# Identity products into unread PSUM columns ahead of three waits in each state step of an RWKV-7 layer kernel

## The chip, the cores and the metric

The kernel runs on one NeuronCore of a Trainium2 chip. The metric is device time in microseconds (us) from launch to end, as a median over runs of the same program. One NeuronCore has a matrix engine (TensorE, here PE), a vector engine (VectorE, DVE), a scalar engine (ScalarE, ACT), GpSimd (POOL) and a queue engine that mostly starts DMAs (SyncE, SP). Each engine executes its own instructions in the order in which they were written; they meet through semaphores.

## The reference, cut to what matters

One trunk layer is computed for 128 context tokens and 512 latent tokens. Its first half projects the tokens and mixes them along time, partly by a recurrence with a matrix state per head (8 heads of 64, two directions), partly by a convolution; its second half is a mixture of experts. The change touches the recurrence only:

```python
def step(state, inp):
    r_t, k_t, v_t, w_t, kk_t, b_t = inp
    sa = jnp.einsum('bhvk,bhk->bhv', state, -kk_t)
    state = (state * w_t[:, :, None, :] + sa[..., None] * b_t[:, :, None, :]
             + v_t[..., None] * k_t[:, :, None, :])
    return state, jnp.einsum('bhvk,bhk->bhv', state, r_t)
...
s_final, ys = lax.scan(step, s0.astype(jnp.float32), seq)
```

## The kernel before, in words

The kernel has three parts: a front (modulation, input projection, first 350 us), the mixing (350 to about 715 us), and output projection, routing and experts behind it. The change is in the mixing, in the function `pe_mix`.

The recurrence is computed in chunks of 64 tokens. The work is cut into five units. Units 0 to 3 are the latent tokens, one direction and two pairs of heads each (`NU` is 5); each has 8 chunks in a row, so 8 state steps. Unit 4 is the context, with 2 wide steps. In the texts "step 3" is the step with index 3 of its unit, and X3, T3, S3, Y3 are its parts:

- X multiplies the chunk's keys by the state (line 1270, banks 6 and 7); DVE adds a prepared term and takes the result to memory (line 1113).
- T multiplies by the inverse of the chunk's triangular matrix (line 1279, banks 6 and 7); ACT takes it (line 906).
- S forms the update of the state (line 1288, bank 5); DVE adds it to the decayed state (line 1129), and the next X waits for that.
- Y forms the chunk's output (lines 1302 and 1306, bank 4); DVE adds it up (line 1146).

Each of X, T and S has four small matmuls here, of 64 columns. All data is float32, and the trace shows each float32 matmul as two passes, so four matmuls are "x8" there.

Between these parts, in the same program order, stands the preparation of the next unit: shifted inputs (DVE line 972), two low-rank products (PE line 1184), norms (PE line 1193), the chunk's Gram matrices (PE line 1206, taken by DVE line 1032), transposes (PE line 1218), a product `mv` (PE line 1228), and the inversion of the triangular matrices. The inversion is a long series of small vector operations (DVE lines 1079 and 1081), then a trip through DRAM, a copy by ACT (line 885), and three groups of 32 by 32 matmuls, `place` (line 1247), `merge_y` (line 1250) and `merge_z` (line 1253), whose results DVE copies (lines 1089 and 1096). DVE line 1014 starts the operands of the unit after the next, and waits for the last Y of the unit before.

What stands where is decided by a table of places, `PLACES`, with a number for each event and each engine: `order(engine)` sorts the events by them. In unit after unit the same sequence comes out on PE: T7 stands between `place` and `merge_y`, S7 and Y7 between `merge_y` and `merge_z`, and X0 of the next unit behind `merge_z`; `mv` stands between T3 and S3, and the low-rank products between X4 and T4 and between T4 and S4.

`ident` is the 128 by 128 identity, which lies in memory from the start. X writes at most columns 0 to 127 of banks 6 and 7 in units 0 to 3, and S the same columns of bank 5.

## Time and profile before

| what | value |
|---|---|
| median of 3 runs | 1291.16 us (1287.79 to 1291.67) |
| profiled execution, its own time | 1286.99 us |
| its span, first to last instruction | 1285.2 us |
| PE busy | 926.1 us (72%), 5951 matmul passes |
| PE weight loads | 586.7 us (46%) |
| DVE busy | 613.1 us (48%) |
| ACT busy | 294.1 us (23%) |
| POOL busy | 77.4 us (6%) |
| mean granted clock of TensorE | 0.793 |

The granted clock is the share of 2.4 GHz that TensorE was given: it stands at 1.0 (2.4 GHz) or at 0.5 (1.2 GHz), and a mean between them is a mixture in time. "Busy" of PE goes by modelled ends, which reach a little over the start of the next instruction. The stretches that follow are in microseconds from the start of the span. The page of the profile has a chain of the work that ended last; this chain stops short of the mixing (its first piece stands at 737 us), so the mixing has to be read from waits and from the order of instructions in time.

### The profile page before, as it was taken

The numbers are of one execution on the slowest core, as the hardware profiler recorded it, in microseconds if no ns is written. First come the engines' busy times: TensorE is split into PE (matmuls) and PEld (weight loads), VectorE is DVE, ScalarE is ACT, GpSimd is POOL, SyncE is SP. The second block draws the span as 40 slices with busy tenths as digits, with TensorE's granted clock in tenths as the row PEclk, the third lists the DMA queues.
The fourth block names the chain that finished last, engine by engine and source line by source line (L and its number), as shares of the span: only waits on it lengthen the run. The fifth ranks groups of instructions, "written<-read, shape, count | busy, mean of one in ns | idle before, by whom it ended". The sixth has DMA issues, their size and how long they took to land. (4 is left out here: it accounts for less than half of the span.)

```text
span 1285.2 us, 15475 instructions
## 1 busy us (share of the span) xinstructions
PE 926.1 (72%) x5951; PEld 586.7 (46%) x5951; DVE 613.1 (48%) x1278; ACT 294.1 (23%) x499; POOL 77.4 (6%) x60
## 2 busy tenths in 40 slices
PE   1699988989388677886767667996266999596700
PEld 1365555667265564775657433554222444242300
DVE  2317999364668678677762333243721111021134
ACT  2230000322614335084111343010011111010002
POOL 0000000000010010100100000000010111011031
PEclk9999998989675585665655878986578999798955
DMA  9845512101110111001113380101469999899443
GB/s 332 300 162 209 201 44 70 60 17 26 17 26 1 18 26 17 8 19 17 26 39 130 109 343 1 66 36 46 194 248 397 400 420 419 343 392 379 168 158 147
DMA packets 72743, 193.76 MB, mean 151 GB/s; under 512 B 42309, under 2 KB 42815, under 8 KB 58463
## 3 DMA queue, kind: packets, MB, share of 16 engines
q1 hardware_dynamic: 64416, 174.19, 36.3%
q0 software_dynamic: 5472, 10.53, 2.2%
q10 hardware_dynamic: 2783, 8.06, 1.7%
q8 instruction: 47, 0.77, 0.2%
q14 instruction: 25, 0.20, 0.0%
HBM read 181.80 MB, written 19.34 MB: 157 GB/s over the span
## 5 line engine op out<-in xcount | busy, mean ns | idle before, releaser
L544 PE MATMUL bank<-arena 128*128 128x320 f32 x704 | 200.7, 445 | 14.3 <-DVE arena L436 6.1
L544 PEld LDWEIGHTS bank<-arena 128*128 128x128 f32 x704 | 135.2, 194 | 81.4 <-issue 29.8
L2028 PE MATMUL bank<-arena 128*64 128x512 f32 (+2 forms) x528 | 132.0, 665 | 35.3 <-DMA arena<-in_expert_w_up 34.3
L944 DVE SCALAR_TENSOR_TENSOR arena<-arena 128x655 f32<-128x655 f32 x116 | 104.6, 902 | 4.6 <-DVE arena L944 0.2
L2028 PEld LDWEIGHTS bank<-arena 128*64 128x64 f32 (+2 forms) x528 | 46.4, 151 | 119.3 <-issue 117.9
L1473 PE MATMUL bank<-arena 128*128 128x512 f32 x160 | 77.0, 644 | 11.6 <-issue 11.6
L2108 DVE TENSOR_TENSOR arena<-arena,bank 128x256 f32<-128x256 f32 x17 | 7.2, 422 | 162.9 <-ACT arena L2082 162.9
L2050 PE MATMUL bank<-arena 128*64 128x512 f32 (+2 forms) x264 | 62.4, 599 | 9.9 <-DVE arena L2111 9.9
L906 ACT ACTIVATE arena<-bank 64x128 f32<-64x128 f32 (+1 forms) x68 | 19.9, 293 | 175.2 <-PE bank L1279 173.8
L1473 PEld LDWEIGHTS bank<-arena 128*128 128x128 f32 x160 | 32.8, 208 | 53.1 <-issue 53.1
L1270 PE MATMUL bank<-arena 64*64 64x64 f32 x320 | 25.5, 301 | 42.6 <-DVE arena L1129 34.9
L1279 PE MATMUL bank<-arena 64*64 64x64 f32 x320 | 37.7, 288 | 14.3 <-DVE arena L1113 14.3
L1279 PEld LDWEIGHTS bank<-arena 64*64 64x64 f32 x320 | 31.8, 193 | 28.6 <-DVE arena L1113 17.3
L1157 POOL TENSOR_TENSOR arena<-arena 128x2048 f32<-128x2048 f32 x5 | 18.0, 3608 | 439.2 <-PE bank L1206 439.2
L1081 DVE TENSOR_TENSOR arena<-arena 128x56 f32<-128x56 f32 (+22 forms) x155 | 40.7, 263 | 5.3
L1079 DVE TENSOR_TENSOR arena<-arena 128x56 f32<-128x56 f32 (+22 forms) x155 | 40.5, 262 | 5.3
L1270 PEld LDWEIGHTS bank<-arena 64*64 64x64 f32 x320 | 19.4, 197 | 47.0 <-DVE arena L1129 37.9
L2082 ACT ACTIVATE arena<-bank 128x256 f32<-128x256 f32 x17 | 6.6, 386 | 144.6 <-PE bank L2028 144.6
L2050 PEld LDWEIGHTS bank<-arena 128*64 128x64 f32 (+2 forms) x264 | 20.3, 138 | 40.6 <-issue 27.4
L2101 DVE TENSOR_SCALAR arena<-bank,arena 128x512 f32<-128x512 f32 x17 | 12.8, 751 | 53.6 <-PE bank L2050 53.6
L1247 PE MATMUL bank<-arena 32*32 32x32 f32 x320 | 18.1, 236 | 26.8 <-ACT arena L885 26.8
L1206 PE MATMUL bank<-arena 64*128 64x128 f32 x320 | 31.8, 361 | 7.4 <-issue 4.4
(317 smaller groups left out, 1426.3 us busy)
## 6 DMA issues: line engine op xcount, KB each, us to landing
arena<-in_expert_w_gate SPq DMA_DIRECT2D x33, 1024.0 KB, 14.7
arena<-in_expert_w_up SPq DMA_DIRECT2D x33, 1024.0 KB, 16.9
arena<-in_expert_w_down SPq DMA_DIRECT2D x33, 1024.0 KB, 18.3
arena<-in_ada_w SPq DMA_DIRECT2D x12, 2048.0 KB, 11.0
arena<-in_w_in SPq DMA_DIRECT2D x22, 512.0 KB, 3.7
arena<-expert_rows SPq DMA_DIRECT2D x10, 512.0 KB, 8.2
arena<-in_x_sample SPq DMA_DIRECT2D x8, 512.0 KB, 7.5
arena<-in_w_out SPq DMA_DIRECT2D x1, 4096.0 KB, 15.0
```

Source lines behind the costliest of these rows:

```text
L544: mm = nc.tensor.matmul(psum[4 + 2 * (n % 2) + half][:, 0:HALF], wring[:, n % NWIN, k], hT[:, k, half * HALF:(half + 1) * HALF], start=(k ...
L906: ins_ = nc.scalar.activation(SAV[b][0:64, i::steps(u), C * h:C * h + C], psum[6 + h][0:64, 0:n * C].rearrange("p (n c) -> p n c", c=C), A ...
L944: chain(nc.vector.scalar_tensor_tensor(acc, src, w, acc, ALU.mult, ALU.add))
L1079: chain(nc.vector.tensor_tensor(tmp, UL[:, 0:t, t:t + 1].broadcast_to(w), WI[:, t:t + 1, j0:16].broadcast_to(w), ALU.mult))
L1081: ins_ = nc.vector.tensor_tensor(WI[:, 0:t, j0:16], WI[:, 0:t, j0:16], tmp, ALU.add)
L1206: mm = nc.tensor.matmul(psum[BANK[f"g{q + h}"]][:, n * P:(n + 1) * P], BK[r, gc_, :], AR[b][r, gc_, :], start=True, stop=True)
L1247: mm = nc.tensor.matmul(bank[lo, c], GM[b][lo, p_, 0:32], ident[lo, 0:32], start=True, stop=True)
L1270: mm = nc.tensor.matmul(psum[6 + h][0:64, k * C:(k + 1) * C], AR[b][r, gc_, 0:C], ST[r, i % 2, k, :], start=True, stop=True)
L1279: mm = nc.tensor.matmul(psum[6 + h][0:64, k * C:(k + 1) * C], GM[b][0:64, GC * h + gc_, 0:C], XS[0:64, at:at + C], start=True, stop=True)
L1473: mm = nc.tensor.matmul(psum[2 * (i % 2) + n][:, :], lhs, wout[:, c, n * 512:(n + 1) * 512], start=(c == 0), stop=(c == 7))
L2028: mm = nc.tensor.matmul(psum[2 + n % 2][r, :], xeT[:, n % 2, c, r], gu[:, :, c, :], start=(c == 0), stop=(c == KD - 1))
L2050: mm = nc.tensor.matmul(psum[5 + h][r, :], hidT[:, n % 2, c, r], wd[:, c, h * 512:(h + 1) * 512], start=(c == 0), stop=(c == 1))
```

## The change

In units 0 to 3, PE multiplies the identity by itself: four times before it waits for the state in front of X (not in the very first step), three times before it waits in front of T, and three times before it waits in front of S. The results go to columns 256 to 383 of bank 6 (ahead of X) or bank 5 (ahead of T and S), and nothing reads them. Ahead of the four in front of X stands a wait for the copy of the previous T, which stood a few instructions later before. No other engine's program changes.

```diff
+        def extra_work(bank, at, n):
+
+            for _ in range(n):
+                nc.tensor.matmul(psum[bank][:, at:at + P], ident, ident, start=True, stop=True)
+
         def pe_mix():
...
+                    if g and u < NU - 1:
+                        pe.wait_ge(s_SAS, g)
+                        extra_work(6, 256, 4)
                     pe.wait_ge(s_ST, g + u + 1)
...
                 elif ev == "T":
                     g = step_at(u, i)
+                    if u < NU - 1:
+                        extra_work(5, 256, 3)
                     pe.wait_ge(s_XS, g + 1)
...
                 elif ev == "S":
                     g = step_at(u, i)
+                    if u < NU - 1:
+                        extra_work(5, 256, 3)
                     pe.wait_ge(s_SAS, g + 1)
```

On PE at the change of units, before (T7 is line 1279, X0 of the next unit line 1270; a float32 matmul is one row entry here):

```order
L1247 MATMUL bank<-arena 32x32 x32
L1279 MATMUL bank<-arena 64x64 x4
L1250 MATMUL bank<-arena 32x32 x32
L1288 MATMUL bank<-arena 64x64 x4
L1302 MATMUL bank<-arena 64x64 x4
L1306 MATMUL bank<-arena 64x64 x4
L1253 MATMUL bank<-arena 32x32 x32
L1270 MATMUL bank<-arena 64x64 x4
```

The same place now (line 1163 is `extra_work`; the old lines 1247, 1279, 1250, 1288, 1253 and 1270 are 1252, 1289, 1255, 1300, 1258 and 1278):

```order
L1252 MATMUL bank<-arena 32x32 x32
L1163 MATMUL bank<-arena 128x128 x3
L1289 MATMUL bank<-arena 64x64 x4
L1255 MATMUL bank<-arena 32x32 x32
L1163 MATMUL bank<-arena 128x128 x3
L1300 MATMUL bank<-arena 64x64 x4
L1314 MATMUL bank<-arena 64x64 x4
L1318 MATMUL bank<-arena 64x64 x4
L1258 MATMUL bank<-arena 32x32 x32
L1163 MATMUL bank<-arena 128x128 x4
L1278 MATMUL bank<-arena 64x64 x4
```

Three identity products now stand between `place` and T7, three between `merge_y` and S7, and four between `merge_z` and X0.

On PE in steps 3 and 4 of a unit, before (`mv` is line 1228, the low-rank products line 1184):

```order
L1279 MATMUL bank<-arena 64x64 x4
L1228 MATMUL bank<-arena 64x64 x32
L1288 MATMUL bank<-arena 64x64 x4
L1302 MATMUL bank<-arena 64x64 x4
L1306 MATMUL bank<-arena 64x64 x4
L1270 MATMUL bank<-arena 64x64 x4
L1184 MATMUL bank<-arena 128x512 x2
L1279 MATMUL bank<-arena 64x64 x4
L1184 MATMUL bank<-arena 128x512 x2
L1288 MATMUL bank<-arena 64x64 x4
```

The same place now:

```order
L1289 MATMUL bank<-arena 64x64 x4
L1233 MATMUL bank<-arena 64x64 x32
L1163 MATMUL bank<-arena 128x128 x3
L1300 MATMUL bank<-arena 64x64 x4
L1314 MATMUL bank<-arena 64x64 x4
L1318 MATMUL bank<-arena 64x64 x4
L1163 MATMUL bank<-arena 128x128 x4
L1278 MATMUL bank<-arena 64x64 x4
L1189 MATMUL bank<-arena 128x512 x2
L1163 MATMUL bank<-arena 128x128 x3
L1289 MATMUL bank<-arena 64x64 x4
L1189 MATMUL bank<-arena 128x512 x2
```

Identity products stand now behind `mv` and behind each low-rank product, ahead of the next part of the step.

## Rows read from the trace of the kernel before

**Rows 1.** The page: the span, and the granted clock in 40 slices (tenths).

```profile
span 1285.2 us, 15475 instructions
...
PEclk9999998989675585665655878986578999798955
```

**Rows 2.** Windows: stretch, length, busy of PE, PEld, DVE, ACT, POOL (instructions), granted clock, DMA.

```profile
391.90:398.60 6.70, 6.70 (x68) 6.67 (x65) 5.98 (x22) 2.35 (x5) 0.00 (x0) 0.50 0.00 0
400.80:404.40 3.60, 3.60 (x5) 1.14 (x4) 3.36 (x8) 1.62 (x3) 0.00 (x0) 0.50 0.02 7
411.40:414.70 3.30, 3.04 (x4) 1.17 (x4) 3.09 (x7) 0.20 (x1) 0.00 (x0) 0.50 0.00 0
414.70:418.10 3.40, 2.11 (x33) 1.40 (x32) 3.19 (x7) 1.38 (x3) 0.00 (x0) 1.00 0.00 0
513.90:523.70 9.80, 9.80 (x161) 9.32 (x162) 2.88 (x5) 1.72 (x4) 0.00 (x0) 0.50 0.01 2
350.00:735.00 385.00, 287.33 (x3318) 237.68 (x3319) 250.37 (x636) 134.61 (x239) 14.44 (x4) 0.63 0.13 32
```

**Rows 3.** Waits of PE, 350 to 715 us: who waited for whom, us, times, longest.

```profile
PE bank L1270 <- DVE arena L1129: 34.9, 16, 5.2
...
PE bank L1279 <- DVE arena L1113: 14.3, 16, 1.6
PE bank L1288 <- ACT arena L906: 13.6, 15, 1.4
```

**Rows 4.** Timeline: start, us, engine, line, operation, shapes, passes; matmuls at either clock.

```profile
580.96 3.78 PE L1193 MATMUL bank<-arena 128*128 128x512 f32 x4 [2.02 <-ACT arena L852]
...
632.27 1.99 PE L1193 MATMUL bank<-arena 128*128 128x512 f32 x4
...
537.96 0.68 PE L1279 MATMUL bank<-arena 64*64 64x64 f32 x8
```

**Rows 5.** Timeline of PE and DVE from unit 1 into unit 2.

```profile
513.85 3.62 PE L1247 MATMUL bank<-arena 32*32 32x32 f32 x64 [3.45 <-ACT arena L885]
...
517.40 1.11 PE L1279 MATMUL bank<-arena 64*64 64x64 f32 x8
...
523.86 1.23 DVE L1014 SCALAR_TENSOR_TENSOR arena<-arena 128x1024 f32<-128x1024 f32 x1 [0.68 <-PE bank L1306]
...
528.62 0.69 PE L1270 MATMUL bank<-arena 64*64 64x64 f32 x8 [1.35 <-DVE arena L1109]
...
530.10 1.11 PE L1279 MATMUL bank<-arena 64*64 64x64 f32 x8 [0.78 <-DVE arena L1113]
...
531.93 0.69 PE L1288 MATMUL bank<-arena 128*64 128x64 f32 x8 [0.73 <-ACT arena L906]
...
533.61 2.08 PE L1206 MATMUL bank<-arena 64*128 64x128 f32 x16
...
536.42 0.60 DVE L1113 TENSOR_TENSOR arena<-bank,arena 64x128 f32<-64x128 f32 x2 [1.30 <-PE bank L1270]
```

**Rows 6.** Timeline of steps 3 and 4 of unit 0.

```profile
399.48 0.29 DVE L1129 TENSOR_TENSOR arena<-bank,arena 128x128 f32<-128x128 f32 x1 [0.34 <-PE bank L1288]
...
400.17 0.68 PE L1270 MATMUL bank<-arena 64*64 64x64 f32 x7
400.78 3.78 PE L1184 MATMUL bank<-arena 64*128 64x512 f32 x4
...
401.72 0.60 DVE L1113 TENSOR_TENSOR arena<-bank,arena 64x128 f32<-64x128 f32 x2
...
410.03 0.29 DVE L1129 TENSOR_TENSOR arena<-bank,arena 128x128 f32<-128x128 f32 x1 [1.38 <-PE bank L1288]
```

**Rows 7.** Timeline: DVE in step 4 of unit 2, step 1 and step 4 of unit 3.

```profile
577.90 0.29 DVE L1129 TENSOR_TENSOR arena<-bank,arena 128x128 f32<-128x128 f32 x1
...
628.48 1.42 DVE L1032 TENSOR_TENSOR arena<-bank,arena 128x512 f32<-128x512 f32 x2 [1.20 <-PE bank L1206]
...
655.48 0.60 DVE L1113 TENSOR_TENSOR arena<-bank,arena 64x128 f32<-64x128 f32 x2
```

## The prediction, made before the changed kernel ran

> **What bounds the kernel now.** I read the page first, for the span and the clock in slices [rows 1]. The slices from about 350 us on show the granted clock at five to eight tenths where the front had nine. The windows say it in one number: from 350 to 735 us the clock is 0.63, with PE busy 287 and DVE 250 of 385 us [rows 2]. So neither engine is full; they wait for each other in turn. The waits of PE say where: X waits 16 times for DVE, 34.9 us; T 16 times, 14.3 us; S 15 times, 13.6 us [rows 3]. These are about half of the 32 steps. In the other half PE comes to X, T or S late, straight from preparation work, and has no wait to fill. That is the reading on which all below rests: an identity product is free in a wait, and costs its full time where PE is late and somebody waits for it.
>
> Next I read what raises the clock. `mv` (line 1228, 64 by 64) runs 6.7 us without a gap at 0.50; the low-rank product (64 rows) fills 3.6 us at 0.50; the 32 by 32 groups and step 7 between them fill 9.8 us at 0.50. The norm product (128 by 128) ran at 0.50 and the stretch right behind it at 1.00 [rows 2]. What PE did before the rise is a product over all 128 rows and columns of the array; behind the three smaller kinds no rise shows in these rows. The identity products have the norm product's 128 by 128 form, and that is why I expect a rise where several of them stand close together.
>
> The Trainium skill, "TensorE: Matmul & The Clock Gate", section "Why this matters for your kernels", tells to close PE's idle gaps so that it keeps the full clock. By that rule alone the change gives full clock throughout the mixing, which is the third rival below. The trace agrees for the norm product and disagrees for `mv`.
>
> **What one insertion costs.** No row shows this product, so I price it by columns. Eight passes of 64 columns (512) take 1.11 us at 0.5, four passes of 512 (2048) take 3.78; at 1.0 it is 0.68 and 1.99 [rows 4, 5]. A line through them gives 1.74 ns a column at 0.5 and 0.85 at 1.0. The next instruction starts 0.07 us before a modelled end (T at 517.40, `place` ends at 517.47 [rows 5]). Three products are six passes, 768 columns: 1.49 us at 0.5, 0.83 at 1.0. Four are 1024 columns: 1.93 and 1.05. The bounds are nothing, where a wait covers them, and 1.93. In all there are 31 times four and 64 times three, 316 products.
>
> In a bare wait it is as follows. X0 starts at 528.62 and ends at 529.31, T0 starts at 530.10: three products at 0.5 end at 530.73, T is 0.63 late. T's matmuls end at 531.21, S starts at 531.93: late by 0.70 [rows 5]. At 1.0 the 0.83 fits in both. I take lateness at 0.5 and none at 1.0. Waits of several us (X3, X6) hide everything.
>
> **The change of units (part A).** `place`, T7, `merge_y`, S7, Y7 stand on PE from 513.85 without a gap, and DVE line 1014 then waits 0.68 us for Y7 [rows 2, 5]. That is the path: two insertions of three, at 0.5 since what stands around them is small, 3.0 us. PE could not hide them, though T's input was long there: T starts where `place` ends. X0 waits 1.35 us behind `merge_z`; four products take 1.93, of which 1.42 are covered: 0.5. Three changes of units at 3.5 are 10.5 us. Unit 3 into unit 4 has the first two insertions only: 3.0.
>
> The page named above, section "Part 3: Packing small matmuls — row/col tiling", says that matmuls keep program order. The row of T7 agrees. Would PE pass a real matmul ahead, part A were 0 and the sum 12 us.
>
> **Steps 0 and 1 (part B).** T0 is 0.63 late; S0 half of 0.70, since the clock should rise somewhere behind the first insertions. The Gram product (2.08 us, line 1206) then runs at 1.0 and saves 0.99 (by the ratio 1.99 to 3.78). X1 has no wait, its four products cost 1.05, its own passes give back 0.3. DVE waits 1.30 for X1 [rows 5], so all of it counts: 0.63 + 0.35 - 0.99 + 1.05 - 0.3 = +0.7. Three units make 2.2. In unit 3 DVE also waited 1.20 us for a later Gram product [rows 7]; of this 1.0 goes: -0.3.
>
> **Steps 3 and 4 (part C).** T3 is 0.63 late, `mv` stays at 0.5, S3 stands behind it with three more products: 2.1 us late, and DVE was waiting for S3 already (0.34). X4 stands right behind Y3: 1.8 more. Here insertions and whole-array work come thick (three, then four products), so I let the clock rise within the first low-rank product (3.78): -1.1. Then T4's insertion +0.83, T4 -0.43, the second low-rank product -1.76, S4's insertion +0.83, S4 -0.2. Sum +2.1 at S4, for which DVE waited 1.38 [rows 6]. The other path gives nearly the same: X4 ended at 400.85, is 4.05 late, DVE wanted it at 401.72, so is 3.2 late, less the 1.38: 1.8. I take 2.1 for units 0 and 1. In unit 2 DVE did not wait for S4 [rows 7], so S3's 2.1 stays. In unit 3 DVE takes X4 at 655.48 with no vector work of line 972 between, and nearly the whole 4.05 arrives: 3.7. Part C is 10.0.
>
> **Taken at nothing.** Steps 1 and 2 behind X1 run at 1.0 already and DVE or the trip through DRAM binds. X3 stands behind a wait of about 4.4 us (the longest of X's waits is 5.2 [rows 3]). Steps 5 and 6 end before `place`, which waits 3.45 us for ACT and DRAM [rows 5]: that cover would have to be gone for them to cost 1 to 2 us a unit. The last vector operation of the inversion stands ahead of X6, so it sees X5 at most. ACT, SP and POOL have the same programs; the banks' written columns are read by nobody.
>
> **Sum.** 10.5 + 3.0 + 2.2 - 0.3 + 10.0 = +25.4 us. Against the profiled execution's 1287.0 this is 1312.4; its time is 4.2 below the median shown, 1291.2, to which I add the same: 1317 us.
>
> **Rivals.**
> - *The clock survives the wait before X3.* Insertions ahead of S2 and X3 fill part of that wait, so `mv` (6.7 us) would run at 1.0 and be done early. For it: the steps before run at 1.0. Against it: some 3 us stay empty and what follows is small. Part C becomes the end of DVE's waits, -(0.34 + 1.38) in units 0 and 1, -0.3 and 0 in the others: -3.7 instead of 10.0. Time 1303.
> - *The clock hardly rises.* Then nothing is given back. Part A stays 13.5. B is 0.63 + 0.70 + 1.93 = 3.3, four times, 13. C is 0.63 + 1.49 + 1.93 + 1.49 + 1.49 = 7.0 in two units, about 5 and 4 in the others: 23. Sum 50, time 1341. Against it: whole-array work did raise the clock behind the norm product [rows 2].
> - *Faster: the full clock holds in the whole mixing, the 32 by 32 groups too.* The place where it decides is the change of units: 9.88 us from 513.85 to Y7's end, times 0.53 and with two insertions of 0.83, is 6.9, so -3.0, four times. B becomes 1.05 - 0.99 - 0.3, -0.7 over three units and -1.2 in unit 3; C -3.7. Sum -17.6, time 1274. It beats the price as soon as `place` and `merge_y` run at 1.0: half of 7 us is more than 1.7. Against it: those groups fill 9.8 us at 0.50 [rows 2], behind a wait of 3.45 us.
> - *No change.* Gains and lateness cancel, or most lateness falls into waits that I count as path: 1291.
>
> **How the numbers follow.** The forecast has 0.48, the surviving clock 0.17, the low clock 0.13, the faster case 0.12, no change 0.10. The likeliest case's own range is 1307 to 1326. The range for the time reaches from 1291, where no change lies and the surviving clock is inside, to 1338, just short of the low clock. A measurement of this kernel can tell 0.3% (3.9 us) from nothing. Slower has 0.48 + 0.17 + 0.13 = 0.78, same 0.10, faster 0.12.
>
> **What would show it.** Part A: T7 and S7 start about 1.5 us later behind `place` and `merge_y` than the rows here, clock 0.5, and DVE's wait before line 1014 is 3 us longer. Part B: a granted clock of 1.0 at the first Gram product. Part C: `mv` at 0.5, the second low-rank product at 1.0, S3 late by 2 us. The insertion itself: 1.5 us for three products at 0.5, 0.8 at 1.0. The clock from 350 to 735 us should rise from 0.63 to about 0.75. I am wrong if `place` and `merge_y` run at 1.0, or if the extra passes take half my price.

## The result and the profile after

The changed kernel takes 1302.5 us (median of 4 runs, 1300.7 to 1306.3), beside 1290.8 us for the kernel before on the same chip (4 runs). The ratio is 1.0099, with an interval of 1.0069 to 1.0128. It is slower by about 12 us; the forecast was slower by 26. The time lies in the range that was given, but the rise is less than half of the forecast one, and the time is that of the first rival (1303).

The profiled run of the changed kernel is the slowest of its four (1306.25 us), and its span is 19.2 us longer than before. Of this, 11.1 us are there when unit 4 starts; 1.1 of them stand already at X0 of unit 0, ahead of every added product. The other 8.1 us come in behind unit 4's start, some 5 of them behind 953 us, where the experts' matmuls are and PE has the same work as before. They aren't explained here, so the shifts inside the mixing are compared with the median, not with the two spans.

The same lines of the page as in [rows 1], after:

```profile
span 1304.4 us, 16739 instructions
...
PE 989.1 (76%) x6583; PEld 647.5 (50%) x6583; DVE 613.4 (47%) x1278; ACT 293.9 (23%) x499; POOL 77.5 (6%) x60
...
PEclk9899999989689598686895777987578999798855
```

PE has 632 passes more, which are the 316 products with two passes each. DVE and ACT do the same as before. Of the eleventh to the twenty-third slice of the clock, which are the mixing, ten stood at five or six tenths before; five do now. The window from 350 to 735 us says it as a number, beside 0.63 in [rows 2]:

```profile
350.00:735.00 385.00, 335.21 (x3924) 289.88 (x3925) 245.33 (x626) 128.19 (x232) 14.44 (x4) 0.79 0.11 28
```

The clock went from 0.63 to 0.79, a little more than the 0.75 forecast. PE is busy for 335 instead of 287 us.

The waits of PE after, from 350 to 730 us since the mixing ends later now, in the columns of [rows 3] (who waited for whom, us, times, longest):

```profile
PE bank L1278 <- DVE arena L1129: 21.8, 15, 4.1
...
PE bank L1300 <- ACT arena L906: 4.9, 4, 1.6
...
PE bank L1289 <- DVE arena L1113: 3.9, 3, 1.6
```

T (line 1289) and S (line 1300) hardly wait at all now: 3 and 4 waits are left of 16 and 15. The products have filled them, and at half clock they reach beyond them.

### Where the time went, in time order

From both traces I read, for each of units 0 to 3, when X0 starts, when X1 starts, when `place` starts, and when X0 of the next unit starts. The table holds the differences after minus before, in us:

| stretch | unit 0 | unit 1 | unit 2 | unit 3 | sum | forecast |
|---|---|---|---|---|---|---|
| X0 to X1 (part B) | +2.3 | +2.2 | +2.2 | 0.0 | +6.7 | +1.9 |
| X1 to `place` (part C) | -2.0 | -3.3 | -0.8 | -2.8 | -8.9 | +10.0 |
| `place` to the next X0 (part A) | +2.8 | +2.9 | +3.7 | +2.8 | +12.2 | +13.5 |
| sum | +3.1 | +1.8 | +5.1 | 0.0 | +10.0 | +25.4 |

With the 1.1 us at X0 of unit 0 this is the 11.1 us at unit 4. Part A is near its forecast. Part C has the other sign. Part B is three and a half times its forecast.

Part C of the forecast was about steps 3 and 4. Of the -8.9 us, -5.7 stand there, between X3 and X5 (-2.0, -2.1, -0.5 and -1.1), and -3.3 between X1 and X3. Not all of it comes from the insertions: in the trace of the kernel that has only those at the change of units (second experiment), and so none in steps 1 to 6, the way from X1 to `place` is 3.4 us shorter than before too. Beside that trace, part C is -5.6.

The timeline of the changed kernel at the three places follows: steps 2 and 3 of unit 0 (X3 is line 1278, T3 line 1289, `mv` line 1233, S3 line 1300; line 1163 is the added product) and the first low-rank product (line 1189), then the change from unit 1 to unit 2 (`place` is line 1252, `merge_y` 1255, `merge_z` 1258), then step 1 of unit 2 (the Gram product is line 1211). The columns are start, us, engine, line, operation, shapes, passes, and in brackets the idle time before it and who ended it.

```profile
390.53 1.06 PE L1163 MATMUL bank<-arena 128*128 128x128 f32 x8
...
392.81 0.45 PE L1278 MATMUL bank<-arena 64*64 64x64 f32 x8 [1.23 <-DVE arena L1129]
393.19 0.94 PE L1163 MATMUL bank<-arena 128*128 128x128 f32 x6
...
394.57 3.72 PE L1233 MATMUL bank<-arena 64*64 64x64 f32 x61
398.22 0.94 PE L1163 MATMUL bank<-arena 128*128 128x128 f32 x6
399.08 0.45 PE L1300 MATMUL bank<-arena 128*64 128x64 f32 x8
...
402.78 1.98 PE L1189 MATMUL bank<-arena 64*128 64x512 f32 x4
...
517.01 2.74 PE L1252 MATMUL bank<-arena 32*32 32x32 f32 x64 [0.94 <-ACT arena L885]
519.68 1.65 PE L1163 MATMUL bank<-arena 128*128 128x128 f32 x6
521.26 1.11 PE L1289 MATMUL bank<-arena 64*64 64x64 f32 x8
522.30 3.62 PE L1255 MATMUL bank<-arena 32*32 32x32 f32 x64
525.85 1.65 PE L1163 MATMUL bank<-arena 128*128 128x128 f32 x6
...
529.29 1.23 DVE L1014 SCALAR_TENSOR_TENSOR arena<-arena 128x1024 f32<-128x1024 f32 x1 [0.78 <-PE bank L1318]
...
532.64 2.08 PE L1163 MATMUL bank<-arena 128*128 128x128 f32 x8
534.65 0.69 PE L1278 MATMUL bank<-arena 64*64 64x64 f32 x8
...
539.47 0.70 PE L1300 MATMUL bank<-arena 128*64 128x64 f32 x8
...
541.15 1.66 PE L1211 MATMUL bank<-arena 64*128 64x128 f32 x16
542.73 1.16 PE L1163 MATMUL bank<-arena 128*128 128x128 f32 x8
543.82 0.45 PE L1278 MATMUL bank<-arena 64*64 64x64 f32 x8
```

At X3, PE is idle for 1.23 us. X3, T3 and `mv` then run at full clock: `mv` ends at about 398.2, 3.9 us after its first pass. The same place of the kernel before, X3 (line 1270) and most of `mv` (line 1228), is this:

```profile
389.72 0.69 PE L1270 MATMUL bank<-arena 64*64 64x64 f32 x8 [4.41 <-DVE arena L1129]
...
392.05 6.71 PE L1228 MATMUL bank<-arena 64*64 64x64 f32 x61
```

Here the wait was 4.41 us and the same 61 passes took 6.71 us. That is the step where the forecast went wrong.

At the change of units both insertions of three stand at half clock, 1.58 us from their start to the next start, and nothing covers them. They push T7, `merge_y`, S7 and DVE line 1014 back. `place` itself ran partly at full clock (2.74 instead of 3.62 us), which paid back 0.9 of it in this unit; so it did in units 0 and 3 (2.71 and 3.24 us), but not in unit 2 (3.62).

In steps 0 and 1 of unit 2, S0 starts 4.82 us behind X0, where it was 3.31 [rows 5]. The Gram product takes 1.58 to the next start instead of 2.01, and the four products take 1.09 more: 1.51 - 0.43 + 1.09 = 2.2 us at X1.

### The profile page after: what moved, and what is told of

Its sections match the earlier page's. It is cut to its first block and busy times, and to the rows that moved or that the text cites. A ratio compares the mean times of both kernels' runs of the same rounds, so it can differ in the third digit from the quotient of the medians.

```text
span 1304.4 us, 16739 instructions
## 1 busy us (share of the span) xinstructions
PE 989.1 (76%) x6583; PEld 647.5 (50%) x6583; DVE 613.4 (47%) x1278; ACT 293.9 (23%) x499; POOL 77.5 (6%) x60
## 5 line engine op out<-in xcount | busy, mean ns | idle before, releaser
L544 PEld LDWEIGHTS bank<-arena 128*128 128x128 f32 x704 | 135.6, 195 | 81.2 <-issue 30.0
L1163 PE MATMUL bank<-arena 128*128 128x128 f32 x632 | 115.0, 332 | 0.0
L1163 PEld LDWEIGHTS bank<-arena 128*128 128x128 f32 x632 | 96.4, 229 | 13.6 <-issue 7.2
L1485 PE MATMUL bank<-arena 128*128 128x512 f32 x160 | 78.6, 655 | 11.6 <-issue 11.6
L1485 PEld LDWEIGHTS bank<-arena 128*128 128x128 f32 x160 | 33.4, 212 | 54.1 <-issue 54.1
L1278 PE MATMUL bank<-arena 64*64 64x64 f32 x320 | 19.1, 252 | 25.6 <-DVE arena L1129 21.8
L1113 DVE TENSOR_TENSOR arena<-bank,arena 64x128 f32<-64x128 f32 (+1 forms) x68 | 20.9, 307 | 31.2 <-PE bank L1278 29.7
L1289 PE MATMUL bank<-arena 64*64 64x64 f32 x320 | 32.5, 261 | 3.9 <-DVE arena L1113 3.9
L514 PE MATMUL bank<-arena 128*32 128x512 f32 x192 | 30.6, 643 | 3.2 <-DMA arena<-in_ada_w 3.2
## 6 DMA issues: line engine op xcount, KB each, us to landing
arena<-in_expert_w_down SPq DMA_DIRECT2D x33, 1024.0 KB, 18.9
arena<-in_ada_w SPq DMA_DIRECT2D x12, 2048.0 KB, 10.9
```

Source lines behind the costliest of these rows:

```text
L514: mm = nc.tensor.matmul(psum[m % 2][g:g + 32, :], condP[:, k, :], w[:, k, :], start=(k < 4), stop=(k >= 4))
L544: mm = nc.tensor.matmul(psum[4 + 2 * (n % 2) + half][:, 0:HALF], wring[:, n % NWIN, k], hT[:, k, half * HALF:(half + 1) * HALF], start=(k ...
L1113: ins_ = nc.vector.tensor_tensor(XS[0:64, 8 * C * h:8 * C * h + n * C].rearrange("p (n c) -> p n c", c=C), psum[6 + h][0:64, 0:n * C].rear ...
L1163: nc.tensor.matmul(psum[bank][:, at:at + P], ident, ident, start=True, stop=True)
L1289: mm = nc.tensor.matmul(psum[6 + h][0:64, k * C:(k + 1) * C], GM[b][0:64, GC * h + gc_, 0:C], XS[0:64, at:at + C], start=True, stop=True)
L1485: mm = nc.tensor.matmul(psum[2 * (i % 2) + n][:, :], lhs, wout[:, c, n * 512:(n + 1) * 512], start=(c == 0), stop=(c == 7))
```

## Experiments

All kernels are the changed kernel with the edit shown, except where it says otherwise. Each ratio is against the kernel before on the same chip. Where a diff changes only conditions, the three lines are those of X, T and S in this order.

### The change of units, taken out and by itself

```diff
-                    if g and u < NU - 1:
+                    if g and u < NU - 1 and i > 0:
...
-                    if u < NU - 1:
+                    if u < NU - 1 and i < 7:
...
-                    if u < NU - 1:
+                    if u < NU - 1 and i < 7:
```

> The changed kernel without the insertions ahead of T7, S7 and X0, all others kept. Theory 1 (the changed kernel pays at the change of units, about 2.9 us each time from the start of the 32 by 32 groups to X0 of the next unit, four times, and its other parts nearly cancel): 11 to 12 us less than the changed kernel's 1302.5, so 1291, no different from before. Rival (the cost is spread evenly over the 95 places where products were put, 11.7 us over 95; 11 places go): 1.4 us less, so 1301.

Measured: 1291.6 us, ratio 1.0014 (0.9992 to 1.0037). Without X0's, T7's and S7's insertions the loss is gone: 10.9 us less than with all. So all the other insertions cost nothing in sum that could be told from noise (the interval reaches from -1 to +5 us), where the forecast had 11.9 us for them.

The opposite, only those at the change of units:

```diff
+                    if g and u < NU - 1 and i == 0:
...
+                    if u < NU - 1 and i == 7:
...
+                    if u < NU - 1 and i == 7:
```

> Insertions only ahead of T7, S7 and of X0 of units 1 to 3, 11 of 95 places. Theory 1 (they stand on the path at half clock and cost 2.9 us at each of four changes of units whatever the rest does): 10 to 12 us slower than before, 1301. Rival (they cost so much only where the other insertions have made PE late): 0 to 4 us slower.

Measured: 1301.3 us, ratio 1.0087 (1.0057 to 1.0117). In its trace the way from `place` to the next X0 is longer by 3.75, 3.75, 3.76 and 3.17 us, and the clock of the mixing is 0.63, as before. This is part A of the forecast (3.5, 3.5, 3.5, 3.0) by itself. The two experiments agree: part A alone is as large as the whole loss, and B and C cancel within the noise.

### Is it the clock, or only that PE is kept from waiting?

The products take the same number of columns, but use 64 of the 128 rows and columns of the array:

```diff
-                nc.tensor.matmul(psum[bank][:, at:at + P], ident, ident, start=True, stop=True)
+                nc.tensor.matmul(psum[bank][0:64, at:at + P], ident[0:64, 0:64], ident[0:64], start=True, stop=True)
```

> The changed kernel with each identity product on 64 rows and 64 columns of the array instead of 128 and 128, with the same 128 columns streamed and the same number of passes, so each takes PE as long. Theory 1 (what is given back comes from the clock, and the clock rises or stays behind products over the whole array): the granted clock from 350 to 735 us falls from 0.79 back to 0.63 or below, mv runs at 0.5, and the time goes to what I had worked out for a clock that hardly rises, 1330 to 1341. Rival (any product keeps the clock, since it closes the gaps): clock 0.79 and 1302.

Measured: 1325.1 us, ratio 1.0271 (1.0242 to 1.0300). Its window:

```profile
350.00:735.00 385.00, 360.76 (x3606) 310.21 (x3606) 236.53 (x611) 122.46 (x223) 14.44 (x4) 0.62 0.11 27
```

PE is busy for 361 of 385 us, more than in any other kernel here, and the clock stays at 0.62. The same insertions over the whole array gave 0.79 and 22.6 us less. In the trace of the narrow products part C is 24.0 us longer than before, where the whole-array ones made it 8.9 us shorter. So what pays for the insertions of parts B and C is the clock. Filling the gaps as such does not.

Two things that I had expected did not come: the time is below 1330, and `mv` did not run at half clock in all units. In unit 1 of this kernel it is

```profile
494.51 3.54 PE L1233 MATMUL bank<-arena 64*64 64x64 f32 x58
```

which is full clock, as in units 2 and 3; in unit 0 it took 6.8 us in all, at half. The waits before X3 were 1.74, 0, 0.57 and 0 us. So where the clock was up, with the kernel's own norm product and transposes (128 by 128) run at it, narrow products in a short wait were enough to keep it through `mv`. The rise came later than with the whole-array products, though (at 379 instead of 371 us in unit 0), and after `mv` the clock was at half again within 4 us.

The Trainium skill, "TensorE: Matmul & The Clock Gate", section "Part 1: The HAM clock gate (the "warmup" mystery)", says that the throttled state is the default and that activity releases it. For the whole-array products the trace agrees (0.63 to 0.79); for 64 by 64 products that keep PE busy for 94% of the stretch it does not (0.62).

### Does the insertion ahead of X3 keep the clock through `mv`?

```diff
-                    if g and u < NU - 1:
+                    if g and u < NU - 1 and i != 3:
...
-                    if u < NU - 1:
+                    if u < NU - 1 and i != 2:
```

(the second is S's condition; T's is unchanged)

> The changed kernel without the insertions ahead of S2 and X3, all others kept. Theory 1 (these fill part of the wait before X3 and so keep the clock at 1.0 through mv): mv falls back to 0.5, S3 starts some 3.5 us later in each unit, and the time rises from 1302.5 by 6 to 14 us, toward the 1316 of my forecast. Rival (the clock stays for another reason, for instance the denser work in steps 1 and 2, or the insertion ahead of T3): mv at 1.0 and 1302 or a little less.

Measured: 1309.1 us, ratio 1.0173 (1.0140 to 1.0206), 6.6 us more than with them. X3 and `mv` of unit 0:

```profile
391.44 0.45 PE L1278 MATMUL bank<-arena 64*64 64x64 f32 x8 [2.75 <-DVE arena L1129]
...
393.20 6.62 PE L1233 MATMUL bank<-arena 64*64 64x64 f32 x61
```

The wait is 2.75 us instead of 1.23, X3 still runs at full clock (0.45), and the clock falls at `mv`. It fell there in unit 3 too; in units 1 and 2 it had fallen within the wait already, and X3 took 0.69 us. `mv` ran at half in all four units. Seven products a unit, in or just ahead of a wait, save 6.6 us over four units by standing there. With `mv` at half, X3 to X5 is 0.7, 1.7, 2.3 and 3.8 us longer than before, 8.4 in sum; the forecast had 2.1, 2.1, 2.1 and 3.7 for these steps under the same condition.

Next, only the insertion ahead of X3, but of 16 products:

```diff
-                    if g and u < NU - 1:
+                    if g and u < NU - 1 and i == 3:
...
-                        extra_work(6, 256, 4)
+                        extra_work(6, 256, 16)
```

(none ahead of T and S)

> The kernel before with insertions at one place only: 16 identity products ahead of X3 of units 0 to 3, 3.4 us at full clock, in a wait of about 4.4 us. Theory 1 (an insertion wholly inside a wait costs nothing and carries the clock over it): mv at 1.0, S3 no longer waited for, the low-rank products at 1.0 if the clock lasts; 1.7 us less in units 0 and 1, 0.3 in unit 2, 1 to 3 in unit 3: 1284 to 1287, faster than before by 4 to 7 us. Rival (one filled wait is not enough, the clock falls within mv as its products are small): 1291, the same as before.

Measured: 1288.8 us, ratio 0.9994 (0.9974 to 1.0013): no change, and the 1284 to 1287 expected were missed. `mv` ran at full clock in two units, partly in a third, and at half in unit 0. There the clock fell at T3, which had waited 0.78 us for its input, just ahead of `mv`. In units 2 and 3 T3 waited as long (0.77 and 0.78) and the clock stayed. So a filled wait is not always enough when another one stands between it and the work that is to profit.

The insertions of steps 3 to 5 as they are, those ahead of S2 too:

```diff
+                    if g and u < NU - 1 and 3 <= i <= 5:
...
+                    if u < NU - 1 and 3 <= i <= 5:
...
+                    if u < NU - 1 and 2 <= i <= 5:
```

> Insertions only ahead of S2 and of X, T and S of steps 3 to 5. Theory 1 (the cost stands in steps 0 and 1 and at the change of units, the gain in steps 3 to 5, 1 to 2 us a unit at the start of the 32 by 32 groups): 4 to 7 us faster than before, 1283 to 1286, clock from 350 to 735 us about 0.72. Rival (steps 3 to 5 cost as much as they bring, and what the changed kernel got back there was its own lateness hidden under DRAM and DVE): 1290, no change.

Measured: 1289.2 us, ratio 1.0014 (0.9990 to 1.0038): no change, and my 1283 to 1286 was missed. Without steps 0 and 1 being late, PE comes to X3 earlier. The wait there is 2.96, 2.46, 2.57 and 1.47 us, and `mv` ran at half clock in units 0 and 2. Twelve products ahead of X3 instead of four, on top of this edit, should mend it:

```diff
-                        extra_work(6, 256, 4)
+                        extra_work(6, 256, 12 if i == 3 else 4)
```

> As the kernel with insertions ahead of S2 and in steps 3 to 5 only, but with twelve products ahead of X3 instead of four, 2.6 us at full clock in a wait of 3 to 4 us. Theory 1 (in some executions the clock falls within mv since the wait before X3 is only partly filled; unit 2 of the kernel without the change of units shows it): mv at 1.0 in all units, 1 to 3 us less than with four. Rival (what decides is what stands behind X3, not the wait before it): the same time as with four.

Measured: 1284.8 us, ratio 0.9965 (0.9944 to 0.9986). This one is faster than before, and 4.4 us faster than with four. In unit 0:

```profile
385.44 2.84 PE L1163 MATMUL bank<-arena 128*128 128x128 f32 x24
389.47 0.45 PE L1278 MATMUL bank<-arena 64*64 64x64 f32 x8 [1.19 <-DVE arena L1129]
...
391.22 3.72 PE L1233 MATMUL bank<-arena 64*64 64x64 f32 x61
```

`mv` was at full clock in all four units. Two smaller kernels bear on the same: 16 ahead of X3 and three ahead of T3 only, none ahead of S,

```diff
+                    if g and u < NU - 1 and i == 3:
+                        extra_work(6, 256, 16)
...
+                    if u < NU - 1 and i == 3:
```

> Insertions only where PE waits anyway in step 3: sixteen products ahead of X3 and three ahead of T3. With sixteen ahead of X3 alone mv ran at 1.0 wholly in two units, partly in one and not in one, and the time was 0.9994 of before. Theory 1 (the three ahead of T3 keep the clock into mv in all units at no cost, since they fit in T3's wait at full clock; behind mv the clock falls as before): mv at 1.0 four times, 1 to 3 us faster than before, 1287 to 1289. Rival (what the kernel with twelve and steps 3 to 5 gained came from the low-rank products of step 4 at 1.0): no different from before.

with 1286.2 us, ratio 0.9974 (0.9952 to 0.9995), and the same with four ahead of X4 added:

> As the kernel with sixteen ahead of X3 and three ahead of T3, and four more ahead of X4, behind Y3. Theory 1 (those four cost 1.05 us where PE is late, and bring the two low-rank products of step 4, 3.7 us each at half clock, to 1.0, of which DVE's wait of 1.4 us for S4 can be gained): 2 to 4 us faster than without them, 1284 to 1286, and as fast as the one with insertions in steps 3 to 5 or faster. Rival (four are too few, the clock falls in the low-rank products): 1 us slower than without them.

with 1285.0 us, ratio 0.9963 (0.9942 to 0.9983). In both `mv` ran at full clock in all units. The 1.2 us between them, where 2 to 4 had been expected, can't be told from nothing.

The wait before X3 and the clock at `mv`, units 0 to 3, over these kernels:

| kernel | wait before X3, us | clock at `mv` |
|---|---|---|
| before | 4.41, 5.23, 4.23, 3.23 | 0.5 in all |
| changed | 1.23, 1.34, 1.45, 0.73 | 1.0 in all |
| none ahead of S2 and X3 | 2.75, 3.11, 2.96, 3.03 | 0.5 in all |
| 16 ahead of X3 alone | 0.85, 0.53, 0.45, 0 | 0.5, partly, 1.0, 1.0 |
| steps 3 to 5 | 2.96, 2.46, 2.57, 1.47 | 0.5, 1.0, 0.5, 1.0 |
| steps 3 to 5, 12 ahead of X3 | 1.19, 0.55, 0.64, 0 | 1.0 in all |
| none at the change of units | 1.48, 1.35, 2.59, 1.05 | 1.0, 1.0, 0.5, 1.0 |
| narrow products | 1.74, 0, 0.57, 0 | 0.5, 1.0, 1.0, 1.0 |
| changed, and eight ahead of `place` (below) | 1.39, 1.44, 1.22, 0.73 | 0.5, 1.0, 1.0, 1.0 |

So a short wait goes with a full clock at `mv` in most units, not in all: 1.39 us in the last row is as short as in the changed kernel, and the clock fell there as `mv` began.

### What do the insertions of steps 0 and 1 cost?

```diff
+                    if g and u < NU - 1 and i != 1:
...
+                    if u < NU - 1 and i > 1:
...
+                    if u < NU - 1 and i > 1:
```

> The changed kernel without the insertions ahead of T0, S0, X1, T1 and S1. Theory 1 (steps 0 and 1 make X1 2.2 us late in units 0 to 2, of which the trip through DRAM hides up to 1): 3 to 7 us less than the changed kernel's 1302.5, 1296 to 1299. Rival (the insertions in steps 0 and 1 bring the clock up and pay for themselves, as I had it to within 0.7 us a unit): 1302 or more.

Measured: 1302.4 us, ratio 1.0101 (1.0066 to 1.0135). Nothing was gained (known to some 4 us), where 3 to 7 us had been expected. X1 is back where it was behind X0 (within 0.15 us), so the 2.2 us a unit are real. But `mv` fell to half clock in units 0 and 1 (waits before X3 of 2.13 and 3.25 us). If the two effects cancel, twelve products ahead of X3, on top of that edit, must bring the gain out:

```diff
-                        extra_work(6, 256, 4)
+                        extra_work(6, 256, 12 if i == 3 else 4)
```

> The changed kernel without the insertions of steps 0 and 1, and with twelve products ahead of X3 instead of four. Without those of steps 0 and 1 PE came to its wait before X3 earlier, that wait was 2 to 3 us in units 0 and 1, and mv fell to 0.5 there; the time did not move (1302.4). Theory 1 (the insertions of steps 0 and 1 do two things that cancel: they make X1 2.2 us late, and by that lateness shorten the wait before X3, so that mv keeps its clock; filling the wait by other means leaves the first saved): mv at 1.0 in all units and 1296 to 1299. Rival (steps 0 and 1 cost nothing on the path): 1302.

Measured: 1293.6 us, ratio 1.0042 (1.0015 to 1.0068): 8.9 us less than the changed kernel, more than the 3 to 6 expected. `mv` ran at full clock in all four units. The traces show where it comes from, beside the changed kernel: part B is 6.9 us shorter, part C 2.5 us longer, and part A 3.6 us shorter, since `place` here ran wholly at full clock in three units (2.21 us), which I had not expected. In the kernel just above, with four products ahead of X3, part B is as much shorter, but part C is 9.6 us longer. So the lateness of steps 0 and 1 costs 6.7 us and, without other help for the wait before X3, earns back about as much by shortening it.

### Can the clock be brought into the 32 by 32 groups?

The third rival's point of decision was `place` and `merge_y` at full clock. The changed kernel has no insertion in the wait before `place`. This kernel has only that one, eight products in each of units 0 to 3 (`u` in the edit is the unit whose matrices `place` prepares, one further), and none of the changed kernel's:

```diff
-                    pe.wait_ge(s_wcopy, 2 * (u + 1))
+                    extra_work(5, 256, 8 if ev == "place" and u else 0); pe.wait_ge(s_wcopy, 2 * (u + 1))
```

> The kernel before with eight identity products ahead of place only (line 1252, the first group of 32 by 32 matmuls) of units 1 to 4, behind X7, in a wait of 1.9 to 4.2 us. Theory 1 (the products raise the clock in the wait or in the group; place then takes 2.0 to 2.7 us instead of 3.6, and the clock falls within the next group, whose products are small): 0 to 4 us faster than before. Rival (what my third rival of the prediction had, the clock stays up through merge_y and merge_z): 8 us or more faster. Third (in unit 2 the wait is shorter than the products, which then delay place by 1.5 us, and the clock is not up in time elsewhere): 0 to 2 us slower.

Measured: 1279.1 us, ratio 0.9909 (0.9879 to 0.9939). It is the fastest kernel of this study, 10.6 us below the kernel before and 23 us below the changed one. I had expected at most 4 us. The change from unit 1 to unit 2:

```profile
505.50 3.78 PE L1163 MATMUL bank<-arena 128*128 128x128 f32 x16
509.21 2.53 PE L1252 MATMUL bank<-arena 32*32 32x32 f32 x64
511.67 0.68 PE L1289 MATMUL bank<-arena 64*64 64x64 f32 x8
512.28 2.84 PE L1255 MATMUL bank<-arena 32*32 32x32 f32 x64
515.05 0.69 PE L1300 MATMUL bank<-arena 128*64 128x64 f32 x8
...
516.72 3.62 PE L1258 MATMUL bank<-arena 32*32 32x32 f32 x64
...
521.69 0.69 PE L1278 MATMUL bank<-arena 64*64 64x64 f32 x8 [1.35 <-DVE arena L1109]
```

From the start of `place` to that of `merge_z` it is 7.51 us; in the kernel before this is the stretch of 9.80 us at half clock [rows 2], in which `place` took 3.62 us [rows 5]. The clock rose early in `place`, held through T7 and into `merge_y` (2.84 instead of 3.62 us), and was back at half by S7. In unit 0 it rose ahead of `place` (2.21 us) and lasted until the end of `merge_y` (2.31); in unit 3 it fell within `place`. In unit 2 `place` itself started 1.7 us later behind X1 than before, which is lost again; in the others it was at most 0.4 later. From `place` to the next X0 the four units gave -3.16, -2.29, -2.30 and -0.79 us. The clock of the whole mixing is only 0.66: little of it is raised, but at the right place.

Does this gain stand beside the changed kernel's cost? All insertions, and the eight:

> The changed kernel with all its insertions, and eight more products ahead of place of units 1 to 4. Theory 1 (the insertions ahead of T7 and S7 cost 1.6 us each only at half clock; with the clock up at place they cost 0.9 each and keep it up through merge_y and merge_z): the stretch from place to X0 of the next unit, 2.9 us longer than before in the changed kernel, becomes 1 to 3 us shorter than before, and the time 12 to 20 us less than 1302.5, so 1283 to 1290. Rival (they stand on the path and cost the same whatever the clock does; the groups give back what they gave in the kernel with eight ahead of place alone): 10 to 11 us less, 1292.

Measured: 1294.1 us, ratio 1.0046 (1.0024 to 1.0067), 8.4 us less than the changed kernel, though it has more work than any other; 1283 to 1290 had been expected. The change from unit 1 to unit 2 here:

```profile
515.12 2.21 PE L1252 MATMUL bank<-arena 32*32 32x32 f32 x64
517.25 0.94 PE L1163 MATMUL bank<-arena 128*128 128x128 f32 x6
518.12 0.67 PE L1289 MATMUL bank<-arena 64*64 64x64 f32 x8
518.73 3.25 PE L1255 MATMUL bank<-arena 32*32 32x32 f32 x64
521.91 1.65 PE L1163 MATMUL bank<-arena 128*128 128x128 f32 x6
```

`place` ran wholly at full clock, as in all four units. The insertion ahead of T7 costs 0.87 there, the one ahead of S7 still 1.58, and `merge_y` lost the clock within. Whole-array products between the groups did not hold it here, nor in units 0 and 3. In unit 2 `merge_y` and `merge_z` ran at full too (2.29 and 2.21 us), with half clock for some 3.4 us between them, and only there is the way from `place` to the next X0 shorter than before (14.03 us instead of 14.77).

The eight ahead of `place` with the 16, 3 and 4 ahead of X3, T3 and X4:

> Sixteen products ahead of X3, three ahead of T3, four ahead of X4, and eight ahead of place of units 1 to 4; nothing else. Theory 1 (the two gains stand one behind the other on the same path and add: 4.8 and 10.6 us): 15 us faster than before, 1274 to 1276. Rival (what step 3 brings ends in the wait ahead of place, which DRAM and ACT set): no faster than eight ahead of place alone, 1279.

Measured: 1279.5 us, ratio 0.9936 (0.9914 to 0.9958), no faster than with the eight alone. In its profiled run the shifts do add up to X0 of unit 4 (the four units sum to -11.6 us, against -7.8 with the eight alone); at the end of the two spans 1.4 of these 3.8 us are left (1277.4 and 1278.8), and in the medians nothing.

## Why the prediction was right or wrong

**What bounds the kernel, and where lateness counts: right.** The waits that were named are those that were filled, and an insertion in a wait is cheap or better: eight products ahead of `place` brought 10.6 us. An insertion where PE is late and is waited for costs its length: the change of units by itself is 11 us.

**The price of an insertion: nearly right.** Forecast 1.49 us for three at half clock and 0.83 at full, measured 1.58 and 0.87 to the next start; four were 1.93 and 1.05, measured 2.01 and 1.09. Each is up to 0.09 us too low. What each insertion adds to its columns is a small piece that the price had left out.

**Part A: right in size and path, with one mark missed.** 13.5 forecast, 14.4 where it stands alone and 12.2 in the trace of the changed kernel, where `place` was partly at full clock in three units; in the medians 10.9 and 11. DVE's wait just before line 1014 did not become 3 us longer: it is 0.78 instead of 0.68 us. DVE waits ahead of that already, for the later S7 (1.52 us, none before), and line 1014 starts 12.3 us behind `place` instead of 10.0.

**Part B: the term was mis-sized.** It was +0.7 a unit, and +2.2 was measured. I let the clock rise behind the first insertions, so that S0 lost half of its lateness and the Gram product ran at full clock. In the trace T0's and S0's three stand at half clock (T0 +0.7, S0 +1.5 behind X0), and the clock rises only within the Gram product, which saves 0.43 instead of 0.99. The mark that I named, full clock at the first Gram product, was met in its later part only, and in the kernel before the clock rises at nearly the same place without any insertion, behind a stretch with a Gram product:

```profile
366.90:370.30 3.40, 3.40 (x38) 2.85 (x34) 2.09 (x4) 0.00 (x0) 0.00 (x0) 0.50 0.00 0
370.30:373.70 3.40, 2.81 (x42) 2.48 (x40) 3.07 (x7) 0.55 (x2) 0.00 (x0) 0.99 0.00 0
```

The columns are those of [rows 2]. The Gram product uses 64 rows and 128 columns of the array, so the prediction's reading, that a rise stands behind whole-array work, covered only part of the rises in its own trace. In unit 3 the part was 0.0, forecast -0.3.

**Part C: the wrong step.** It said: "`mv` stays at 0.5, S3 stands behind it with three more products: 2.1 us late". I had taken the wait before X3 as 4.4 us, as it stood before. It became 0.7 to 1.5 us. From X2 on PE has 1.6 to 2.2 us more to do before it waits (the insertions ahead of T2, S2 and X3), and X3 follows X2 0.9 to 2.0 us sooner, since X2 came late: without the insertions of steps 0 and 1 the way from X2 to X3 is as before in units 0 to 2 (within 0.3 us), the wait was over 2 us again, and `mv` fell back in units 0 and 1. With the short wait the full clock of step 2 lasted through `mv`, 3.9 instead of 7.1 us. The low-rank products of step 4 then ran at full clock from their first column (1.98 us each in unit 0, where they took 3.78 [rows 6]), and part C is -8.9 us where +10.0 stood (-5.6 beside the trace that has the change of units alone). The first rival had this mechanism at -3.7, as the ends of DVE's waits, with a chance of 0.17. The experiment without insertions ahead of S2 and X3, the most direct test, shows `mv` at half clock in all four units and 6.6 us more. In its trace X3 to X5 is 8.4 us longer than before, so the term was added up nearly right for a `mv` at half; what failed is the premise.

The error could have been seen from rows before: three insertions between X2 and X3, at my own prices 0.83, 0.83 and 1.05 us, stand in the way of that wait, and I subtracted none of them from the 4.4 us on which the term rests. That the clock survives the wait that is left could not be known from them.

**The sum.** In the one trace of each kernel A +12.2, B +6.7, C -8.9 make +10.0, beside +11.7 in the medians. Of the 15.4 us by which the forecast's 25.4 is above that, C is 18.9 too much and A 1.3 too much, and B is 4.8 too little.

**The rivals.** Surviving clock: right in mechanism; that its time is right to 1 us is luck in part, as its part C (-3.7) and its part B (+1.9) were both off by some 5 us in ways that cancel. Clock hardly rises: refuted by 0.79. Its price (1341) is in the direction of the narrow products, which measured 1325 at 0.62; its 23 us for part C stand beside 24.0 in their trace, its 13 for part B beside 8.0. Faster: `merge_y` did not run at full clock in the changed kernel, as I had argued, but in `place` it was partly there in three units, and one insertion ahead of `place` in each unit was enough for a gain of 10.6 us. My argument, that these groups fill 9.8 us at half clock [rows 2], showed only that they don't raise it; it says nothing on whether they hold a clock that is already full, which they did for some us.

**What stays open.** Why the insertions around X3 add nothing in the median to those ahead of `place`. Runs of one kernel differ by more than the gains in question (1286.6 to 1301.0 us over 12 runs with the change of units taken out), and its profiled run lost 8.5 us against the kernel before in unit 2, where the clock fell at `mv`. What decides this from run to run was not found, nor why the clock fell at `mv` behind a wait of 1.39 us in one trace and stayed behind 1.45 us in another. Each kernel has one trace, so shifts of a few us in it can be that run's own. About 9 of the 19 us between the two profiled spans lie outside units 0 to 3 and were not pursued.

## What to carry to other kernels

Work that is there only for the clock belongs into waits, and only into those that end just before a long group of small matmuls on the path; where PE comes late, it costs its full length. Here one insertion in each of the four waits ahead of `place` made the kernel 0.9% faster, while the same kind of product in all waits, late places too, made it 1% slower. When a term rests on a wait's length, take off it everything else that the same sum adds ahead of that wait.

## What the hardware showed that I had not expected

- Small matmuls that did not raise the clock did keep it for some time. With full clock at its start, `mv` (64 by 64) ran 3.9 us at full; `place` and `merge_y` behind the eight products took 2.53 and 2.84 us instead of 3.62 each, with the rise early in `place`. In the kernel before they ran at half from start to end: `mv` behind waits of 3.2 to 5.2 us, in which the clock fell (0.68 from 386 to 390 us in unit 0), `place` with the clock at half ahead of it already.
- PE's busy time alone does not tell the clock. The same insertions with the same columns gave 0.79 over 128 by 128 and 0.62 over 64 by 64 of the array, with PE busy for 335 and 361 of 385 us. Whole-array work is not the only kind ahead of a rise: one stood behind a Gram product of 64 rows (0.50, then 0.99), and narrow products held a full clock through `mv` in three units.
- The length of the wait alone does not decide it. The clock was lost behind 0.85 us in one unit (a second wait of 0.78 us followed at T3) and behind 1.39 us in another kernel, and kept behind 2.46 us in a third.
